# Between FFN and attention: the second norm's sum of squares taken from weighted sums, low parts on GpSimd, four scaled-tile buffers

**Profiler page.** How to read it: one execution, slowest core, us unless ns; L and a number is a source line. 1 busy time by engine, 2 the same in 40 slices (tenths; PEclk the granted TensorE clock), 3 DMA queues, 4 the chain that set the end, 5 groups by cost and what they waited for, 6 DMA issues and landing times.

```text
span 3134.4 us, 38375 instructions
## 1 busy us (share of the span) xinstructions
PE 2935.7 (94%) x14298; PEld 2324.2 (74%) x14298; DVE 1498.8 (48%) x2235; ACT 794.3 (25%) x1396; POOL 1200.4 (38%) x560
## 2 busy tenths in 40 slices
PE   5899999999979999999997998998879999999997
PEld 2578888888757777777766787877758878888885
DVE  6433433433454556666555655747350134444444
ACT  3410000000053333333332223232233332211212
POOL 0254444444422422122211233334244356565554
PEclk8999999999989999999998999988889999999998
DMA  8111111111111010010100121111222221111112
GB/s 363 61 54 50 50 47 47 47 47 47 41 68 41 22 34 27 27 33 27 33 20 14 41 61 32 48 40 54 81 81 100 81 74 61 60 54 66 54 61 114
DMA packets 58221, 185.24 MB, mean 59 GB/s; under 512 B 17300, under 2 KB 17428, under 8 KB 55976
## 3 DMA queue, kind: packets, MB, share of 16 engines
q1 hardware_dynamic: 37152, 152.68, 14.3%
q10 hardware_dynamic: 21000, 31.61, 2.9%
HBM read 163.22 MB, written 21.05 MB: 59 GB/s over the span
## 4 chain that ended last, share of the span: by engine, by line
PE 81%; DVE 10%; ACT 3%; issue 3%; POOL 1%; DMA 1%; DVEq 0%; POOLq 0%; ACTq 0%; SPq 0%
PE ps L597 26%; PE ps L599 25%; PE ps L598 25%; PE ps L720 1%; PE ps L923 1%; PE ps L665 1%; DVE tree L1746 1%; DVE acc L1864 1%; DVE da_sq L2027 1%; PE ps L771 1%; PE ps L683 1%; DVE ml_t L2133 1%; PE ps L914 1%; DMA edge<-edges 1%; ACT sg_g L1696 0%
## 5 line engine op out<-in xcount | busy, mean ns | idle before, releaser
L458 POOL TENSOR_TENSOR slab_hi<-slab_raw,zero 128x1024 fp32r<-128x1024 f32 x227 | 445.3, 1962 | 1557.7 <-PE ps L599 1466.0
L597 PE MATMUL ps<-h_hi,slab_hi 128*128 128x512 f32 x2512 | 1003.7, 400 | 21.9 <-DVE h_lo L1827 15.5
L598 PE MATMUL ps<-h_lo,slab_hi 128*128 128x512 f32 x2512 | 989.6, 394 | 0.0
L599 PE MATMUL ps<-h_hi,slab_lo 128*128 128x512 f32 x2512 | 989.1, 394 | 0.0
L460 POOL TENSOR_TENSOR slab_lo<-slab_raw,slab_hi 128x1024 fp32r<-128x1024 f32 x227 | 573.0, 2524 | 17.8
L597 PEld LDWEIGHTS ps<-h_hi,slab_hi 128*128 128x128 f32 x2512 | 479.6, 191 | 124.5 <-issue 12.9
L599 PEld LDWEIGHTS ps<-h_hi,slab_lo 128*128 128x128 f32 x2512 | 478.2, 190 | 103.8
L598 PEld LDWEIGHTS ps<-h_lo,slab_hi 128*128 128x128 f32 x2512 | 479.3, 191 | 96.0 <-issue 0.2
L1864 DVE TENSOR_TENSOR acc<-ps,acc 128x512 f32<-128x512 f32 x448 | 295.0, 688 | 55.2 <-PE ps L599 53.3
L1871 DVE TENSOR_TENSOR ffn_p<-ps,ffn_g 128x1024 f32<-128x1024 f32 x22 | 26.9, 1225 | 457.0 <-PE ps L599 449.8
L1862 DVE SCALAR_TENSOR_TENSOR resid<-ps,mod,resid 128x512 f32<-128x512 f32 x320 | 212.5, 744 | 0.0
(11 more groups left out here) (296 smaller groups left out, 4043.0 us busy)
## 6 DMA issues: line engine op xcount, KB each, us to landing
slab_raw<-w_in SPq DMA_DIRECT2D x168, 512.0 KB, 3.5
mod_big<-mod_w SPq DMA_DIRECT2D x12, 2048.0 KB, 13.1
slab_raw<-w_c SPq DMA_DIRECT2D x43, 512.0 KB, 3.5
res_scr<-resid ACTq DMA_DIRECT2D x4, 2048.0 KB, 7.4
resid<-res_scr ACTq DMA_DIRECT2D x2, 4096.0 KB, 12.9
gv_scr<-sg_t ACTq DMA_DIRECT2D x16, 512.0 KB, 2.6
slab_raw<-gv_scr SPq DMA_DIRECT2D x16, 512.0 KB, 3.5
resid<-x_t SPq DMA_DIRECT2D x2, 2048.0 KB, 16.6
```

The costliest lines, as they stand in the source:

```text
L458: pool.tensor_tensor(hi, raw[slot][:], zeros, ALU.add).then_inc(hi_done.sem, 1)
L597: pe.matmul(dst, w_h, r_h, start=first, stop=False, skip_group_check=True)
L598: pe.matmul(dst, w_h, r_l, start=False, stop=False, skip_group_check=True)
L599: return pe.matmul(dst, w_l, r_h, start=False, stop=last, skip_group_check=True)
```

**Timings so far.**

| what | before |
|---|---|
| median of 3 runs | 3134.0 us (3133.04 to 3135.56) |
| the profiled execution's own time | 3136.14 us |
| span of its profile | 3134.4 us |
| PE busy | 2935.7 us, 94% |
| DVE / ACT / POOL busy | 1498.8 / 794.3 / 1200.4 us |
| 880 to 890 us: PE busy, granted clock | 5.66 us, 0.81 |
| 890 to 900 us: PE busy, granted clock | 5.73 us, 0.50 |
| 900 to 910 us: PE busy, granted clock | 5.30 us, 0.50 |
| 940 to 960 us: PE busy, granted clock | 20.00 us, 1.00 |
| spill of the residual, 2048 KB each, issue to landing | 7.4 us |

**Task.**

```python
# end of the first block: LayerNorm after the FFN (rows are tokens, D = 1024)
x = layer_norm(ALPHA * x + g2 * swiglu(x * (1.0 + sc2) + sh2, w_in, w_out), ln_g1, ln_b1)
...
# start of the second block: RMS norm, then the projections of attention, gates, mLSTM
def rmsnorm(x, g):
    return x * lax.rsqrt(jnp.mean(x * x, axis=-1, keepdims=True) + EPS) * g

h = x
hn = rmsnorm(h, l0_pre_g)
p = jnp.einsum('bsd,de->bse', hn, l0_w_in)      # 3-product split: hi*hi, hi*lo, lo*hi
...
h = h + rmsnorm(y, l0_post_g)                   # so h itself is needed again, later
```

**Change tried.** Norm 2's mean square of g·c·r + b (c the centred tile, r the reciprocal deviation of norm 1, g and b its gain and shift) is written as r²·Σg²c² + 2r·Σgb·c + Σb². TensorE takes Σg²c² from norm 1's squares and Σgb·c from the centred tile, with columns of g² and gb as weights; three VectorE operations per half put them together, and Σb² is made once at the start. Norm 2's own squares and their sums go. All low parts of this transition are made by GpSimd. `tmp` is four buffers of one half each instead of two of 1024 tokens, in all three places that use it. ScalarE takes one root ahead of the norm, into an unused column. The order of centring, gain, shift and scaling is new, and the second spill is issued behind the last high part.

```diff
-        tmp = [take(f"tmp{b}", [P, T])[0] for b in range(2)]
+        tmp = [take(f"tmp{b}", [P, HALF])[0] for b in range(4)]
...
-        wide_bank = [(BANK[n], BANK[n + 1]) for n in (4, 2, 2, 2, 4, 2)]
+        wide_bank = [(BANK[n], BANK[n + 1]) for n in (4, 2, 4, 2, 4, 2)]
+        gain_bank, cross_bank = ((BANK[0][:, n * P:(n + 1) * P], BANK[1][:, n * P:(n + 1) * P]) for n in (1, 2))
...
@@ GpSimd
-                    split_low(1)
+                    split_low(1, range(2 * KT))
...
@@ TensorE
+            def weighted_parts(e, k):
+                n = e * KT + k
+                columns = [tile[:, k:k + 1].to_broadcast([P, 32]) for tile in (gain_sq, gain_shift)]
+                pe.wait_ge(n_cent.sem, n_cent.at(1, n))
+                sum_part(cross_bank[e], columns[1], k, resid[:, k, half_of(e)])
+                pe.wait_ge(n_sq.sem, n_sq.at(1, n))
+                sum_part(gain_bank[e], columns[0], k, sq[n % 4][:], opens=False)
+                stat_part(1, e, k, sq[n % 4][:], opens=False).then_inc(n_ssum.sem, 1)
...
             for k in range(4):
-                square_part(1, 0, k)
+                weighted_parts(0, k)
             spread_mean(1, 1)
             for k in range(4, KT):
-                square_part(1, 0, k)
-            for k in range(2):
-                square_part(1, 1, k)
+                weighted_parts(0, k)
             spread_rstd(1, 0)
-            for k in range(2, KT):
-                square_part(1, 1, k)
-            for k in range(KT):
-                square_part(2, 0, k)
-            spread_rstd(1, 1)
-            for k in range(2):
-                square_part(2, 1, k)
+            for k in range(3):
+                weighted_parts(1, k)
             spread_rstd(2, 0)
-            def second_squares(k):
-                if k < 6:
-                    square_part(2, 1, 2 + k)
+            def second_sums(k):
+                if k < 5:
+                    weighted_parts(1, 3 + k)
+                if k == 5:
+                    spread_rstd(1, 1)
                 if k == KT - 1:
                     spread_rstd(2, 1)
...
@@ ScalarE
-            def square_shifted(n):
...
+            def root_shifted(e):
+                act.wait_ge(n_fuse.sem, n_fuse.at(0, 3 * e + 2))
+                act.activation(std_q[e][:], mean_q[e][:], ACT.Sqrt, bias=shift_mean[:, 0:1], scale=1.0 / D).then_inc(n_std.sem, 1)
+            def shift(n):
+                e, k = divmod(n, KT)
+                tile = resid[:, k, half_of(e)]
                 act.wait_ge(n_gain.sem, n_gain.at(0, n))
-                if n >= 4:
-                    act.wait_ge(n_ssum.sem, n_ssum.at(2, n - 4))
-                act.activation(sq[n % 4][:], src, ACT.Square, bias=bias).then_inc(n_sq.sem, 1)
-                act.wait_ge(n_sq.sem, n_sq.at(2, n))
-                act.activation(src, src, ACT.Identity, bias=bias).then_inc(n_out.sem, 1)
+                act.activation(tile, tile, ACT.Identity, bias=par_col("ln_b1", k)).then_inc(n_out.sem, 1)
...
+            act.activation(warm[:], eps[:], ACT.Sqrt)
             mean_out(1, 0)
...
             act.wait_ge(n_out.sem, n_out.at(1, KT - 1))
             save_residual(0)
-            for n in range(KT, KT + 3):
-                square_shifted(n)
-            for n in range(KT):
-                split_high(1, n)
-                if 1 <= n <= 5:
-                    square_shifted(KT + 2 + n)
-            root(2, 1)
+            shift(KT)
+            for n in range(KT + 1, 2 * KT):
+                shift(n)
+                split_high(1, n - 1)
+            split_high(1, 2 * KT - 1)
             act.wait_ge(n_out.sem, n_out.at(1))
             save_residual(1)
-            for n in range(KT, 2 * KT):
-                split_high(1, n)
...
@@ VectorE
+            def mean_square(e):
+                dve.wait_ge(n_rstd.sem, n_rstd.at(*scale_turn(1, e)))
+                dve.tensor_tensor(mean_q[e][:], gain_bank[e], rstd_q[e][:], ALU.mult).then_inc(n_fuse.sem, 1)
+                dve.wait_ge(n_fuse.sem, n_fuse.at(0, 3 * e))
+                dve.scalar_tensor_tensor(mean_q[e][:], cross_bank[e], 2.0, mean_q[e][:], ALU.mult, ALU.add).then_inc(n_fuse.sem, 1)
+                dve.wait_ge(n_fuse.sem, n_fuse.at(0, 3 * e + 1))
+                dve.tensor_tensor(mean_q[e][:], mean_q[e][:], rstd_q[e][:], ALU.mult).then_inc(n_fuse.sem, 1)
...
-                if k >= 2:
-                    dve.wait_ge(s_lo[n % 2].sem, s_lo[n % 2].at(use, (n - 2) // 2))
-                gain(norm, resid, k, e, g_name, s_tmp, tmp[k % 2][:, half_of(e)])
-                if k % 2 == 1:
+                if n >= 4:
+                    dve.wait_ge(s_lo[n % 2].sem, s_lo[n % 2].at(use, (n - 4) // 2))
+                gain(norm, resid, k, e, g_name, s_tmp, tmp[n % 4][:])
+                if k % 2 == 1 and use != 1:
                     split_low(use, n - 1)
...
             for k in range(KT):
                 layer_input(2, 1, 0, k, "l0_pre_g")
-                if k in (1, 3, 5):
-                    gain(1, resid, 5 + k // 2, 1, "ln_g1", n_gain)
+                if k < 5:
+                    gain_first(3 + k)
+                if k < 4:
+                    center(1, KT + 4 + k)
+                if k == 5:
+                    reciprocal(1, 1)
+                    mean_square(1)
+                if k == 6:
+                    gain_first(KT)
             reciprocal(2, 1)
+            gain_first(KT + 1)
             for k in range(KT):
                 layer_input(2, 1, 1, k, "l0_pre_g")
+                if k < 6:
+                    gain_first(KT + 2 + k)
```

More of the change, by code:

```diff
@@ L104, in turn_event, with scale_turn, square_turn @@
     return i if i < 4 else 4 + 2 * (i - 4) + part
+def scale_turn(norm, e):
+    return (1 + e, norm - 1) if norm in (1, 2) else (norm, e)
+def square_turn(norm):
+    return norm if norm < 2 else norm - 1
 def pair_event(t, late):
@@ L163, in build @@
         ffn_b0 = fixed("ffn_b0", [P, KT])
-        lam_prod = fixed("lam_prod", [P, 2])
+        lam_prod = fixed("lam_prod", [P, 3])
+        shift_sq = fixed("shift_sq", [P, KT])
+        gain_sq = fixed("gain_sq", [P, KT])
+        gain_shift = fixed("gain_shift", [P, KT])
+        shift_mean = fixed("shift_mean", [P, 1])
+        warm = fixed("warm", [P, 1])
         lam_exp = fixed("lam_exp", [P, 2])
@@ L301, in build @@
         mod_mm, mod_out, mod_turn, mod_col = beat("mod_mm"), beat("mod_out"), beat("mod_turn"), beat("mod_col")
-        lam_mm, lam_x, dve_first = beat("lam_mm"), beat("lam_x"), beat("dve_first")
+        lam_mm, lam_x, dve_first = beat("lam_mm"), beat("lam_x", 2), beat("dve_first")
         px, p_sum, p_diff, px_step, p_done = beat("px"), beat("p_sum"), beat("p_diff"), beat("px_step"), beat("p_done")
@@ L313, in build @@
         post_h = [beat(f"post_h{b}", KT) for b in range(2)]
+        n_fuse = beat("n_fuse", 6)
         n_res, n_gain = beat("n_res", KT), beat("n_gain", 2 * KT)
         spill, refill, acc_zero = beat("spill", 32), beat("refill", 16), beat("acc_zero")
-        post_t = beat("post_t", 2 * KT)
         store = beat("store", 16)
@@ L473, in split_low @@
                     pool.wait_ge(s_hi.sem, s_hi.at(use, n))
-                    pool.tensor_tensor(h_lo[:, k, half_of(e)], tmp[k % 2][:, half_of(e)], h_hi[:, k, half_of(e)].bitcast(F32),
-                                       ALU.subtract).then_inc(s_lo[1].sem, 1)
+                    pool.tensor_tensor(h_lo[:, k, half_of(e)], tmp[n % 4][:], h_hi[:, k, half_of(e)].bitcast(F32),
+                                       ALU.subtract).then_inc(s_lo[n % 2].sem, 1)
             def residual(use, ns=range(1, 2 * KT, 2)):
@@ L480, in residual @@
                     e, k = divmod(n, KT)
-                    pool.wait_ge(post_t.sem, post_t.at(use, n))
+                    pool.wait_ge(n_gain.sem, n_gain.at(use + 1, n))
                     tile = resid[:, k, half_of(e)]
@@ L660, in project_out_in, with sum_part, stat_part @@
                 project_out(n, o, r_h, r_l, slot, in_split, in_mm)
-            def stat_part(norm, e, k, tile):
+            def sum_part(bank, weights, k, tile, opens=True):
                 for g in range(4):
-                    mm = pe.matmul(stat_bank[norm][e][32 * g:32 * g + 32, :], ones[:, 0:32], tile[:, g * P:(g + 1) * P],
-                                   start=(k == 0), stop=(k == KT - 1), skip_group_check=True)
-                return mm
+                    mm = pe.matmul(bank[32 * g:32 * g + 32, :], weights, tile[:, g * P:(g + 1) * P],
+                                   start=(opens and k == 0), stop=(k == KT - 1), skip_group_check=True)
+                return mm
+            def stat_part(norm, e, k, tile, opens=True):
+                return sum_part(stat_bank[norm][e], ones[:, 0:32], k, tile, opens)
+            def weighted_parts(e, k):
[6 more added lines that the diff above has]
+                stat_part(1, e, k, sq[n % 4][:], opens=False).then_inc(n_ssum.sem, 1)
             def mean_part(norm, e, k):
@@ L675, in square_part @@
```

(112 more changed lines are left out.)

1 line of the change is left out of this document (removed).

**Forecast.** Two norms in series were taken to bound the transition; 13 us won by the first projection shrink to about 3 behind the late spill, plus perhaps 0.5 from buffers, giving 3131 us, range 3125 to 3136.

**After the run.** New time over old: 0.997, so close to no change.

| | before | after |
|---|---|---|
| median | 3134.0 us (15 runs, 3127.69 to 3143.97) | 3123.64 us (15 runs, 3120.59 to 3130.83) |
| ratio, with its 95% interval | | 0.997 (0.9962 to 0.9979) |
| the profiled execution's own time | 3136.14 us | 3129.05 us |
| span of its profile | 3134.4 us | 3127.3 us |
| PE busy | 2935.7 us | 2932.1 us |

Executions of one kernel scatter by 10 to 16 us, and fall in bands: the kernel after nine times at 3120.6 to 3124.2 and six times at 3127.9 to 3130.8 us, the kernel before twice near 3128, twelve times at 3132.4 to 3135.8 and once at 3144.0 us. So the median before is one of its upper band and the median after one of its lower band; the means are 3134.0 and 3124.9 us (worked out from the runs). The profiled execution of each kernel is of its upper band.

A forecast was written before the change was run, and what follows sets the result against it.

The forecast's parts named there:

- The step that failed: TensorE behind the second spill of the residual: projections resume about 3 us earlier than before, not 10.
- What bounds the transition: Last FFN product to first projection: two norms in series set the pace, twelve squares alone 8.5 us, not TensorE's arithmetic or DMA.
- The start of the projections: After the last FFN product: first projection starts near 895 instead of 908.9, 13 us earlier.
- The three sums: TensorE ahead of the first norm's root: two added sums per tile, about 0.8 us a tile instead of 0.27.
- the three small operations: VectorE, forming the second norm's sum: three small dependent operations per half, about 1.1 us.
- The first root: ScalarE's root of the first norm, after the last FFN product near 875: comes near 884.
- the second scale: Spread of the second norm's scale, ahead of the first projection: near 892.
- The length of the first half: First half of the projections: VectorE's centre, gain and scaled tile, about 2.1 us a step, make it about 20 us, was 17.
- The low parts on GpSimd: Projections: each low part costs 1.30 us on GpSimd; their slipping is one condition for ending slower, about 3138 us.
- The late spill: After the last high part near 929, residual's second spill lands near 937; the value copy waits, with TensorE behind it.
- The buffers in the other norms: The smaller buffers in the other two norms: worth perhaps 0.5 us.
- The sum and the range: Whole kernel: 3131 us, range 3125 to 3136; faster by over 0.2% 0.28, within 0.2% 0.66, slower 0.06.

**Why the prediction was right and wrong.**

The main cause of the measured gain (3134.0 to 3123.64 us, ratio 0.997, interval 0.9962 to 0.9979; a second time, on another chip, 3133.41 to 3127.84 us, 0.9979) is that the second norm no longer waits for its own squares: its sum comes from weighted sums over the first norm's tiles. With all of the change but the weighted sums and the order that they allow, the kernel took 3137.67 us (1.001, 1.0 to 1.0021); with the four buffers alone 3133.52 us (0.9997); with the buffers, the sums and the order but the low parts shared as before, 3127.80 us (0.9976, 0.9965 to 0.9986), against 3134.44 us on that chip. In the traces the first projection starts 17.35 us after the last FFN product instead of 34.48. Of these 17.1 us 14.9 lie between the first norm's root and the second's, where the squares were, and 3.3 behind the second root, where VectorE's reciprocal no longer stands behind gains of the other half. The sums were never run without the order, nor the order, or the table load taken off the path, without the sums.

**The step that failed.** The forecast was that TensorE resumes only 3 us earlier behind the late spill, and that the kernel gains about that. This term was mis-sized: TensorE resumed 9.2 us earlier in the profiled execution (931.11 against 940.27). Counted from the last FFN product it was 6.0 us (59.90 against 65.89), and 8.4 us in a second trace of the same kernel (57.48). The way to the first projection and the second half of the projections had each been counted 3.3 us too long. At the last key copy 4.24 us were left of it, and 6.64 in the second trace.

**What bounds the transition: right.** The prediction named the two norms in series, the second squaring only what ScalarE had shifted. TensorE's wait for those squares, 8.6 us, is in the trace of before and also in that of the kernel with all but the sums, and gone after. One reading was too wide: of the twelve squares counted as standing in between, eight belong to the first half; the others are of the second half. And it said that neither TensorE nor a DMA sets the pace around there; in the new order TensorE paces the first half, and the spill holds TensorE up.

**The start of the projections: right in kind, 3 us short.** It was put at 895, which is 13.9 us ahead of 908.9, not the 13 that was said; from the last FFN product the gain is 17.1. The three sums cost 0.66 us a tile there (tiles begin at 873.41 and 874.07), forecast at 0.8, and the three small operations 0.9 us (880.86 to 881.80), forecast at 1.1. The first root came 8.3 us after the last FFN product, forecast at 9.6 (884 less 874.4), and the second scale was spread after 14.0 us (884.07 plus 1.16, less 871.21), forecast at 17.6 (892 less 874.4). So 1.3 us were over-counted ahead of the root, and 2.2 between root and scale. The spread there took 1.16 us, where the two last ones before had taken 2.08 at half clock; that is 0.9 us of the 2.2, and the forecast does not itemise the rest.

**The length of the first half: the size near, the reason wrong.** It was put at about 20 us, paced by VectorE. It took 23.8 us in the profiled execution, 21.4 in a second one, and 19.9 in a trace of the kernel with the value copy free, which has the same instructions there; TensorE's granted clock was 0.81, 0.92 and 1.00. VectorE does not pace it. It stands idle for 8.09 us before the second half's reciprocal. TensorE does, with three sums beside six products per tile, 2.38 us from one tile's sums to the next (895.00, 897.38, 899.76), and then it waits 2.48 us for the scaled tile that had to stand behind the second half's reciprocal and three small operations. That placing was overlooked. What the profiled execution has over 20 us is half clock: 0.50 from 888.56 to 894.0 us, and again for six products from 908.12. So it is luck that 20 fits the fastest trace.

**The low parts on GpSimd: right to count them as a cost.** In the old order they lengthen each wait for a first low part from 2.4 to 3.0 us, and the kernel took 3137.67 us with them and 3133.52 without. In the new order, where VectorE has two passes a tile, giving the even ones back to VectorE made the way to the first projection 0.5 us longer and the second half 1.8 us, against both traces of the kernel after. One trace shows it; the whole-kernel times, 3127.80 and 3127.84 us on two chips, do not tell the two apart.

**The late spill: right in mechanism, too dear in time.** The last high part was put near 929 us and the landing near 937. They came at 923.1 and about 930.3 (7.15 us in the chain), and TensorE stopped for 3.51 us. Of the 6 us between, 3.17 are an FFN that ended earlier. The second half took 10.8 us from the spread of its scale to the last high part (912.39 to 923.14), where 14 fit the forecast (929 less 895 and 20); the earlier start and the longer first half nearly cancel. Behind the stop the clock is low (0.81 over 931 to 940 us), and the way to the last key copy takes 1.75 us longer than before; the forecast had no term for that.

**The buffers in the other norms: not contradicted.** Half a microsecond was allowed, and the buffers alone measured 0.9997 (0.9985 to 1.0009), which cannot show so little.

**The sum and the range: wrong.** 3131 us was forecast, and 3125 to 3136; the median was 3123.64. The changed stage gives 4.2 and 6.6 us in two pairs of traces (87.85 to 83.61 and to 81.21). The rest of the 10.4 us is how the executions fell: the median of the kernel before is one of its upper band, that of the kernel after one of its lower band. On the second chip both are of the upper band, and the gain is 5.6 us; by the means it is 9.0 and 7.2 us (worked out from the runs). The traces show the bands in the first attention head, 108.3 to 108.8 us in four and 113.6 to 114.7 in four, with the same instructions, at a granted clock of 0.94 against 0.88 to 0.90. The forecast had no term for this. Why a kernel falls in one band or the other stays open. So does whether the change makes the lower band more frequent: 14 of 26 executions of the kernel after are below 3125 us, and in those before, on the three occasions, 2 of 15, 11 of 34 and 6 of 21 are below 3131.

**What freeing the spill showed.** With the value tile moved out of the residual's room TensorE no longer stops, and from the spread of the second half's scale to the last key copy it takes 2.7 and 5.4 us less in two pairs of traces. The kernel took 3128.47 against 3127.84 us: nothing was left. In both pairs one piece of the last attention head is longer by 5.1 and 5.7 us, with the same instructions and no longer waits, at a granted clock of 0.75 and 0.72 instead of 0.82. That gives back about what was won. Why the clock is lower there in that order stays open.

**What to carry to other kernels.**

When a norm follows a norm, the second's sum of squares can be had from sums over the first's centred tiles. What it removes is a serial pass of all tiles, not the cost of a square; in this case it brought the gain, together with the order that it allows. After a stage is shortened by half, list anew what each engine has to do and what must be finished before it: here TensorE's extra sums, the second half's scale, the late spill and a lower clock took back 12.9 of 17.1 us in one trace and 10.5 in another. To see a local gain of 0.2%, take two traces of the same kernel first, and trust the stretches that agree in both. In the whole kernel it shows only over many executions side by side, and when these fall in bands a median can jump from one band to the other.

**What the runs showed of the hardware.**

- TensorE's granted clock after gaps differs between executions of one kernel and moves the total by several microseconds. Two traces of the kernel after have spans of 3127.3 and 3119.3 us at mean clocks of 0.966 and 0.971. The first half of the projections, behind a wait of 3.33 us, took 23.83 and 21.41 us at 0.81 and 0.92, and the first attention head 114.67 and 108.82 us at 0.88 and 0.94. The Trainium skill says in "TensorE: Matmul & The Clock Gate", Part 1 (The HAM clock gate), that the number of matmuls at the low clock after the start changes from run to run of the same kernel. These traces agree, after gaps in the middle.
- A stretch that small steps of several engines pace need not follow TensorE's clock. From the last FFN product to the first projection TensorE was busy for 12.4 of 17.35 us, and the stretch took 17.35 us at a clock of 0.96 and at 1.00. Before, with the second norm's squares, the clock was 1.00 up to the first root (881.69), 0.63 to the second (898.91), where TensorE was busy for 9.88 of 17.22 us, and 0.50 to the first projection.
- One half of the residual, 2048 KB, took 7.15 us from its issue to its landing in the chain, at 300 GB/s over 924 to 931 us, with slab splits running on GpSimd from 927.75 us.
